# Routing per token tile inside the output projection, top-4 by match-replace, and a tenth expert-weight buffer

### Which function is being tuned?

```python
h = h + memory_cross_attention(rmsnorm(h, g_mem_q), rmsnorm(mem, g_mem_kv), w_mem_q, w_mem_kv, w_mem_o)
t = rmsnorm(h, g_ffn).reshape(-1, d)
logits = t @ w_router + b_router
top_v, top_i = lax.top_k(logits, 4)
top_w = jax.nn.softmax(top_v, axis=-1)
gates = jnp.sum(jax.nn.one_hot(top_i, 32) * top_w[..., None], axis=1)
for e in range(32):
    gu = t @ w_gate_up[e] + b_gate_up[e]
    gate = jnp.minimum(gu[:, :1024], 7.0)
    up = jnp.clip(gu[:, 1024:], -7.0, 7.0)
    act = gate * jax.nn.sigmoid(1.702 * gate) * (up + 1.0)
    y = y + gates[:, e:e + 1] * (act @ w_down[e] + b_down[e])
```

### Which lines change?

The expert stage gets a tenth 2 MB buffer: the normalised copy of h2 and the attention's `memo` share one region of 4096 columns, which then holds the second half of the odd expert's up weights. The cross-attention's output `moT` and the transposed h2 move into `work`, so that three more first pieces can be loaded earlier. After those first pieces the refills go gate, up, down for four pairs, gate, down, up for four more, then down, gate, up. Routing goes tile by tile: the router's weights are multiplied by the gain once, the transposes and the router's products stand between parts of the output projection, ScalarE copies the transposes and squares in halves, and the top four are taken by a max, a match-replace and a comparison. The rows are gathered from h2 itself, with the reciprocal root in the one-hot matrix. The transposed gates, the output bias and the count of rounds move into the first expert, and the first gate projection begins before its bias.

```diff
-        xn = sb("xn", TT * D)
+        xm = sb("xm", SLOT)
+        xn, memo = xm[:, 0:TT * D], xm[:, TT * D:2 * TT * D]
...
-        memo = sb("memo", TT * D)
...
-        mq, moT = v3(mid, 4, SLOT, 1024), v3(mid, 4, SLOT + 3072, 1024)
+        mq, moT = v3(mid, 4, SLOT, 1024), v3(work, 4, 512, 1024)
...
-        w_up = [[slot(2, 4, 4 * D), slot(3, 4, 4 * D)], [v3(late, 4), slot(3, 4, 4 * D)]]
+        w_up = [[slot(2, 4, 4 * D), slot(3, 4, 4 * D)], [v3(late, 4), v3(xm, 4)]]
...
+        h2T = v3(work, DC, 2304, DC * S)
...
             load_gate(1, 0, 0)
             wait_filled(sp, "PV", HEADS - 1)
+            load("b_gu", bgu, dram("b_gate_up", "o e (q n) -> (o e q) n", q=4))
             load_gate(0, 1, 1)
             wait_filled(sp, "wo", 7)
-            load("b_gu", bgu, dram("b_gate_up", "o e (q n) -> (o e q) n", q=4))
             load_up(1, 0, 0)
             load_down(0, 0)
+            load_up(1, 1, 1)
             wait_filled(sp, "mq", 3)
             load_up(0, 0, 0)
+            load_up(0, 1, 1)
             wait_filled(sp, "cPV", MEM_HEADS - 1)
+            load_gate(1, 1, 1)
+            wait_filled(sp, "mo", 3)
...
             load_down(1, 0)
-            load_gate(1, 1, 1)
-            wait_filled(sp, "router", 0)
-            load_up(0, 1, 1)
-            sp.wait_ge(rounds_ready, 1)
-            more_pairs = sp.value_load(nit[0:1, 0:1], min_val=E // 2 - 1, max_val=S // SEATS * E // 2 - 1)
...
-            def single_pieces(g, p, e):
-                refill(up_full, g, load_up, 1, p, e)
+            def gate_pieces(g, p, e):
+                refill(gate_used, g + 1, load_gate, 0, p, e)
+                refill(gate_full, g + 1, load_gate, 1, p, e)
+            def up_pieces(g, p, e):
+                refill(up_used, g + 1, load_up, 0, p, e)
+                refill(up_full, g + 1, load_up, 1, p, e)
+            def down_pieces(g, e):
                 refill(down_used, g, load_down, 0, e)
                 refill(down_full, g, load_down, 1, e)
-            def double_pieces(g, p, e):
-                refill(gate_used, g + 1, load_gate, 0, p, e)
-                refill(gate_full, g + 1, load_gate, 1, p, e)
-                refill(up_used, g + 1, load_up, 0, p, e)
-            with sp.Fori(0, AHEAD) as pair:
+            with sp.Fori(0, EARLY) as pair:
                 for p in range(2):
                     g = 2 * pair + p
-                    double_pieces(g, p, (g + 2) & (E - 1))
-                    single_pieces(g + 1, 1 - p, (g + 1) & (E - 1))
-            with sp.Fori(AHEAD, more_pairs) as pair:
+                    gate_pieces(g, p, (g + 2) & (E - 1))
+                    up_pieces(g, p, (g + 2) & (E - 1))
+                    down_pieces(g + 1, (g + 1) & (E - 1))
+            with sp.Fori(EARLY, BETWEEN) as pair:
                 for p in range(2):
                     g = 2 * pair + p
-                    single_pieces(g + 1, 1 - p, (g + 1) & (E - 1))
-                    double_pieces(g, p, (g + 2) & (E - 1))
-            single_pieces(2 * more_pairs + 1, 1, E - 1)
+                    gate_pieces(g, p, (g + 2) & (E - 1))
+                    down_pieces(g + 1, (g + 1) & (E - 1))
+                    up_pieces(g, p, (g + 2) & (E - 1))
+            sp.wait_ge(rounds_ready, 1)
+            more_pairs = sp.value_load(nit[0:1, 0:1], min_val=E // 2 - 1, max_val=S // SEATS * E // 2 - 1)
+            with sp.Fori(BETWEEN, more_pairs) as pair:
+                for p in range(2):
+                    g = 2 * pair + p
+                    down_pieces(g + 1, (g + 1) & (E - 1))
+                    gate_pieces(g, p, (g + 2) & (E - 1))
+                    up_pieces(g, p, (g + 2) & (E - 1))
+            down_pieces(2 * more_pairs + 1, E - 1)
...
-                    for n in range(4):
+                    for n in range(2):
...
+            def h2T_part(i):
+                t, k = i // 2, i % 2
+                transposes("h2T", i, [(P * c, P, h_v[:, t, (4 * k + c) * P:(4 * k + c + 1) * P]) for c in range(4)])
+            for j in range(MEM_HEADS - 1):
+                out_part(j, 2)
             wait_drained(pe, "cPV", MEM_HEADS - 1)
             for n in range(3):
                 out_part(MEM_HEADS - 1, n).then_inc(fill_sem("mo", n), 1)
-            for i in (0, 1):
-                wait_drained(pe, "mo", i)
-            tile_to_T("h2T", h_v, 0)
+            for j in range(2):
+                out_part(j, 3)
+            for k in range(2):
+                wait_drained(pe, "mo", k)
+                h2T_part(k)
+            out_part(2, 3)
+            wait_drained(pe, "mo", 2)
+            h2T_part(2)
+            router = wait_bank(pe, "router")
+            def route(t, k):
+                wait_drained(pe, "h2T", 2 * t + k)
+                for c in range(4 * k, 4 * k + 4):
+                    mm = nc.tensor.matmul(router[:, t * E:(t + 1) * E], h2T[:, c, t * P:(t + 1) * P],
+                                          wr[:, c * E:(c + 1) * E], start=(c == 0), stop=(c == DC - 1))
+                return mm
+            pe.wait_ge(wr_ready, 1)
+            route(0, 0)
+            route(0, 1).then_inc(routed, 1)
             out_part(MEM_HEADS - 1, 3).then_inc(fill_sem("mo", 3), 1)
-            pe.wait_ge(loaded["w_r"], 16)
-            router = wait_bank(pe, "router")
-            for t in range(TT):
-                if t == 1:
-                    for i in (2, 3):
-                        wait_drained(pe, "mo", i)
-                    tile_to_T("h2T", h_v, 1)
-                for c in range(DC):
-                    if c % 4 == 0:
-                        wait_drained(pe, "h2T", 2 * t + c // 4)
-                    mm = nc.tensor.matmul(router[:, t * E:(t + 1) * E], aT_v[:, c, t * P:(t + 1) * P],
-                                          wr[:, c * E:(c + 1) * E], start=(c == 0), stop=(c == DC - 1))
-            mm.then_inc(fill_sem("router"), 1)
...
-            pe.wait_ge(drained[A_BANK], (Y0 + 5) // BANKS)
-            pe.wait_ge(loaded["b_gu"], 16)
-            pe.wait_ge(first_chosen, 1)
-            bias(0, 0, bank[A_BANK])
             pe.wait_ge(sel_ready, 1)
-            b = wait_bank(pe, "rank")
-            product("rank", 0, contract(b[:, 0:E], [tri[:, 0, 0:P]], [sel[:, 0, :]])
-                    + contract(b[:, E:2 * E], [tri[:, t, P:S] for t in range(TT)], [sel[:, t, :] for t in range(TT)])
-                    + contract(b[0:1, 2 * E:3 * E], [one] * TT, [sel[:, t, :] for t in range(TT)]))
-            for i in range(BANKS - 1):
+            b = wait_bank(pe, "rank", 0)
+            product("rank", 0, contract(b[:, 0:E], [tri[:, 0, 0:P]], [sel[:, 0, :]]))
+            route(1, 0)
+            wait_drained(pe, "mo", 3)
+            h2T_part(3)
...
+            def gather_first(k, t):
+                for c in range(4):
+                    mm = nc.tensor.matmul(bank[GATHER_BANK[k]][:, c * P:(c + 1) * P],
+                                          h_v[:, t, (4 * k + c) * P:(4 * k + c + 1) * P],
+                                          oh[:, t, :], start=(t == 0 and c == 0), stop=(t == TT - 1), skip_group_check=True)
+                return mm
+            wait_role(0)
+            pe.wait_ge(first_seats, 1)
+            gather_first(0, 0)
+            route(1, 1).then_inc(fill_sem("router"), 1)
+            wait_role(1)
+            gather_first(1, 0)
+            pe.wait_ge(sel_ready, 2)
+            b = wait_bank(pe, "rank", 1)
+            product("rank", 1, contract(b[:, E:2 * E], [tri[:, t, P:S] for t in range(TT)], [sel[:, t, :] for t in range(TT)]))
+            pe.wait_ge(first_seats, 2)
+            for k in range(2):
+                gather_first(k, 1).then_inc(gathered, 1)
...
-                                              xn_v[:, t, (4 * k + c) * P:(4 * k + c + 1) * P],
+                                              h_v[:, t, (4 * k + c) * P:(4 * k + c + 1) * P],
...
-            pe.wait_ge(gates_ready, 1)
-            for t in range(TT):
-                mm = nc.tensor.transpose(bank[B_BANK][0:E, t * P:(t + 1) * P], gates[:, t, :], ident)
-            mm.then_inc(gatesT_full, 1)
-            pe.wait_ge(seats_ready, 1)
-            pe.wait_ge(normed["h2"], TT)
-            for k in range(2):
-                gather(k)
-                if k == 0:
-                    pe.wait_ge(gatesT_ready, 1)
-                    pe.wait_ge(loaded["b_down"], 16)
-                    nc.tensor.matmul(bank[Y_BANK[2 * k + n]][:, :], gatesT[:, k * P:(k + 1) * P],
-                                     bdown[0:E, n * 512:(n + 1) * 512], start=True, stop=False, skip_group_check=True)
-            wait_drained(pe, "rank")
...
+            def first_gate():
+                wait_role(2)
+                for c in range(DC):
+                    if c % 4 == 0:
+                        pe.wait_ge(xg_ready, c // 4 + 1)
+                        pe.wait_ge(gate_loaded[0][c // 4], 16)
+                    for n in range(2):
```

(237 more changed lines are left out.)

85 lines of the change are left out of this document (32 added, 53 removed).

### What does the profiler show before the change?

The page is one execution under the profiler, slowest core; times in us unless marked ns, Lnnn a source line. Parts: engine busy times, 40 slices in busy tenths (PEclk is TensorE's granted clock), DMA queues, the critical chain, the costliest instruction groups (busy, mean ns, idle before and its releaser), DMA issues.

```text
span 1155.6 us, 13297 instructions
## 1 busy us (share of the span) xinstructions
PE 1100.5 (95%) x5254; PEld 480.6 (42%) x5254; DVE 242.5 (21%) x643; ACT 166.6 (14%) x337; POOL 4.9 (0%) x13
## 2 busy tenths in 40 slices
PE   8999999899999999999999999999999999999986
PEld 4878747534343434343434343433333333333421
DVE  1337523411111111112111111111111111111102
ACT  1315503300110101010101010101010101010101
POOL 0000100000000000000000000000000000000000
PEclk9999999999999999999999999999999999999998
DMA  9355235579999999999999999999999999999995
GB/s 370 165 236 238 83 140 225 221 303 430 427 428 428 431 428 426 399 430 428 428 429 429 427 429 428 429 428 428 429 429 429 428 429 428 428 429 428 429 428 215
DMA packets 32018, 433.97 MB, mean 376 GB/s; under 512 B 3808, under 2 KB 4192, under 8 KB 6272
## 3 DMA queue, kind: packets, MB, share of 16 engines
q1 hardware_dynamic: 31424, 431.63, 88.3%
q10 hardware_dynamic: 576, 2.10, 0.5%
HBM read 432.66 MB, written 1.05 MB: 375 GB/s over the span
## 4 chain that ended last, share of the span: by engine, by line
PE 70%; DMA 22%; DVE 5%; issue 1%; SPq 1%; ACT 0%; DVEq 0%; ACTq 0%
PE bank L781 42%; DMA mid<-in_w_gate_up 16%; PE bank L478 11%; DMA slots<-in_w_gate_up 4%; PE bank L794 4%; PE bank L730 3%; PE bank L752 3%; DVE work L1212 1%; DVE work L1210 1%; DVE work L1209 1%; DMA slots<-in_w_rest 1%; PE bank L827 1%; PE bank L668 1%; PE bank L467 1%; PE bank L679 1%
## 5 line engine op out<-in xcount | busy, mean ns | idle before, releaser
L781 PE MATMUL bank<-slots,work 128*64 128x512 f32 x2304 | 511.6, 594 | 11.0 <-DMA slots<-in_w_gate_up 11.0
L781 PEld LDWEIGHTS bank<-slots,work 128*64 128x64 f32 x2304 | 160.1, 137 | 342.1 <-issue 309.0
L1200 DVE TENSOR_SCALAR work<-bank 128x512 f32<-128x512 f32 x32 | 22.1, 692 | 490.5 <-PE bank L781 490.5
L781 PE MATMUL bank<-mid,work 128*64 128x512 f32 x512 | 114.2, 594 | 4.3 <-DMA mid<-in_w_gate_up 4.3
L1209 DVE TENSOR_SCALAR work<-bank 128x512 f32<-128x512 f32 x32 | 22.1, 692 | 235.0 <-PE bank L781 235.0
L794 PE MATMUL bank<-work 64*128 64x512 f32 x264 | 70.2, 628 | 0.7 <-ACT work L1414 0.7
L781 PEld LDWEIGHTS bank<-mid,work 128*64 128x64 f32 x512 | 36.1, 137 | 79.9 <-issue 67.1
L730 PE MATMUL bank<-memo,aug 128*64 128x512 f32 x256 | 66.6, 598 | 0.0
L752 PE MATMUL bank<-work,xn 128*128 128x128 f32 x512 | 64.2, 280 | 0.6 <-DVE work L1151 0.6
L752 PEld LDWEIGHTS bank<-work,xn 128*128 128x128 f32 x512 | 61.3, 196 | 1.6 <-DVE work L1151 0.8
L781 PE MATMUL bank<-gains_late,work 128*64 128x512 f32 x256 | 57.7, 592 | 0.4 <-DMA gains_late<-in_w_gate_up 0.4
(11 more groups left out here) (189 smaller groups left out, 623.6 us busy)
## 6 DMA issues: line engine op xcount, KB each, us to landing
slots<-in_w_gate_up SPq DMA_DIRECT2D x80, 2048.0 KB, 22.5
slots<-in_w_down SPq DMA_DIRECT2D x64, 2048.0 KB, 18.9
mid<-in_w_gate_up SPq DMA_DIRECT2D x32, 2048.0 KB, 22.8
gains_late<-in_w_gate_up SPq DMA_DIRECT2D x16, 2048.0 KB, 29.3
slots<-in_w_qk SPq DMA_DIRECT2D x1, 4096.0 KB, 26.2
slots<-in_w_mem_kv SPq DMA_DIRECT2D x1, 4096.0 KB, 14.3
slots<-in_w_o SPq DMA_DIRECT2D x1, 4096.0 KB, 22.3
slots<-in_w_rest SPq DMA_DIRECT2D x1, 2720.0 KB, 16.5
```

The costliest lines, as they stand in the source:

```text
L781: mm = nc.tensor.matmul(b[64 * n:64 * n + 64, :], lhsT(c), w[c // 4][:, c % 4, n * 512:(n + 1) * 512], start=(first and c == 0), stop=(c = ...
L1200: V.tensor_scalar(zg, bank[A_BANK][:, :], LIMIT, None, ALU.min).then_inc(gate_ready, 1)
```

### What were the times without the change?

| What | Value |
|---|---|
| time, median of 3 (lowest to highest) | 1157.72 us (1157.38 to 1159.33) |
| the profiled execution | 1157.57 us, span 1155.6 us |
| PE busy | 1100.5 us, 95% of the span |
| chain that ended last, by engine | PE 70%, DMA 22%, DVE 5% |
| DMA moved | 433.97 MB, mean 376 GB/s |
| pieces of 2 MB loaded | 192 |
| DMA rate in 190 to 205, 205 to 215, 215 to 225 us | 141, 13, 374 GB/s |
| DMA rate in 225 to 235, 235 to 245, 245 to 255 us | 258, 231, 428 GB/s |
| DMA rate from 600 to 1100 us | 428 GB/s |
| matmuls with the output bias before the first expert (L770) | 2 x 1.98 us |

### What was predicted before the run?

The prediction took the stream of weight loads to bound the expert stage's end. Its terms, -8.5 us (earlier first gate projection), -4.9 us (one piece fewer) and -2 us (no gap), sum to -15.4 us: 1142.3 us, range 1137 to 1149 us.

### Faster or slower?

The edit saved 1.0% of the run time.

The changed kernel took 1148.42 us (median of 4, 1147.54 to 1149.96) against 1157.62 us for the kernel before in the same set, 9.2 us less. The estimated ratio is 0.9899, with a 95% interval from 0.9867 to 0.993; that would be 11.7 us (8.1 to 15.4), and the quotient of the two medians, 0.992, lies inside the interval. The forecast was 1142.3 us.

A forecast was written before the change was run, and what follows sets the result against it.

The forecast's parts named there:

- The bound: Expert stage: its end follows the weight loads, by time of the first refill, pieces still to come and gaps in the stream.
- The tenth buffer and the refill orders: Expert stage's load stream: one piece fewer after the first refill, -4.9 us; no stall at about the eighth expert, -2 us.
- The start of the first refill: Output projection to first gate projection: shorter routing stretch, with six output parts moved into the cross-attention's queue, -8.5 us net.
- strongest way to a slower result: First expert waits for transposed gates and output bias, frees buffers late, gaps of some 10 us: about 1161 us; slower 0.04.
- That TensorE does not swallow the gain: End of the expert stage: TensorE alone stays about 10 us ahead of the loads, so the gain remains.

### Why was the prediction right in direction and too large?

The change was forecast to win 15.4 us by three terms: the first refill of a weight buffer 8.5 us earlier, one piece fewer to load behind it (4.9 us), and no gap where the order of refills changes (2 us). In the two profiled executions the end came 9.8 us earlier, 9.2 us by the medians: inside the stated range of 1137 to 1149 us, but only by 0.6 us.

**The bound was the right one, and it is the main cause of the outcome.** The end follows the stream of weight loads. The first refill came 6.65 us earlier (231.27 instead of 237.92 us), and from it to the landing of the last up piece the stream took 888.6 instead of 891.8 us, 3.3 us less: together 9.9 us, and the span fell by 9.8 us. With routing and first expert as changed but nine buffers and the old orders the ratio to the kernel before was 0.9959 instead of 0.9899. So buffer and orders are worth some 7 us, and the earlier start, less what the first expert gives back, the rest (2.6 us in that kernel's trace). That trace, with the first refill at about the same time (230.90 us), took 7.7 us longer behind it, though TensorE sets the pace for two thirds of that run. A pair takes 55.8 us on TensorE and 58.7 us by loads, so the loads fall behind by some 3 us with each pair, and a lead in loading shows only at the end, when it is used up. The Trainium skill, HBM Reference, Specifications (TRN2), says that a core which streams alone reaches about 425 GB/s; the trace agrees, with 428 GB/s.

**The tenth buffer and the refill orders: right.** One piece is 4.9 us. The 339 GB/s from 475 to 485 us in the kernel before became 439 and 433 GB/s in the two halves of that window; with nine buffers and the old orders put back, 216 GB/s stood in its first half again.

**The start of the first refill: right in direction, 6.65 us instead of 8.5 us.** This is one mis-sized term, 1.85 us of the miss of 5.5 us in the traces. The forecast let six parts of the output projection move behind the last cross-attention product; by the traces it was four (24 output instructions behind it instead of 16, two to a part). From about 205 us on TensorE has 20 of them in one run of 8.75 us, where the kernel before had 14 in 6.17 us, and from the start of that run to the first gate projection it is still 22.3 us, against 27.5 us before. With both tiles routed after the whole projection the first refill came 5.6 us later, at 236.91 us, and the ratio was 0.9937; 2.0 us of that were the half clock in the gathers (6.25 instead of 4.25 us), so the interleaving by itself makes at most 3.6 us of it. The gates and output bias had to move out too: put back before the first gate projection they cost the whole gain (ratio 0.9995, first refill at 244.81 us), in part as TensorE then ran at half clock. The 6.65 us are also those of one favourable execution: with the same routing code TensorE's clock fell in this stretch in other runs, and the first refill came at 232.57 us (bias behind the down projection) and at 235.80 us (bias left out, where 2.9 us of the delay were there before routing began).

**The first expert: a term that the sum lacked.** The forecast took the stream behind the first refill to be free of new gaps; only its strongest way to a slower result named gaps at the first expert, of some 10 us in all. The sum would have had 884.9 us from the first refill to the last up piece (891.8 - 4.9 - 2), and it was 888.6 us, 3.7 us of the miss. The windows show it: up to 265 us the stream falls some 2.1 MB short of 428 GB/s behind the first refill, where the kernel before fell 0.7 MB short, and the 1.4 MB between them are 3.3 us. The stream stands still near 254 us (16 GB/s from 254 to 255 us), since the first down buffer is refilled 22.9 us behind the first refill instead of 18.6 us, and four pieces take only 19.6 us. With nine buffers and the old orders the gap was about the same (288 and 354 GB/s from 250 to 260 us, here 311 and 360). The remaining 0.4 us isn't assigned.

**Several delays make that gap, and how they share it is not settled.** The traces put the 4.3 us by which the first down buffer is late to three places. The down projection starts 17.4 us behind the first refill (248.68 - 231.27) instead of 14.75 us (252.67 - 237.92); without the output bias it started 15.7 us behind it, so the bias makes 1.7 us of this, which leaves about 1.0 us to the gate bias and the count of rounds that now stand behind and inside the gate projection. From its start to the refill it takes 5.5 instead of 3.9 us, as it ran at half clock. The kernel before had only 1.0 us to spare there (19.6 - 18.6), so the gap stays open when one delay goes. Without the bias the buffer came free 21.35 us behind the first refill, and the stream took 889.1 us. With both tiles routed after the whole projection the code of the first expert was that of the changed kernel, its down projection ran at full clock, the buffer came free 21.25 us behind the first refill, and the stream took 888.1 us. So neither the bias nor the clock opens the gap alone. But with the buffer some 1.6 us sooner the stream gained at most 0.5 us, so something else holds it there too, which no run shows. More delay does cost: with the four largest chosen by comparisons and a scan, as before, that down projection took 9.19 us, the buffer came free 24.6 us behind the first refill, and the stream took 891.2 us. With the bias behind the down projection it took 892.7 us, as the gap moved to the next gate buffer.

**That TensorE does not swallow the gain: right.** The forecast had TensorE some 10 us ahead of the loads; in the profile after, its products of the expert stage wait 10.0 us for weights in all (6.1 + 2.3 + 1.2 + 0.4).

**The choice by match-replace** took 1.12 us instead of 1.86 us for a tile. Its share of the earlier start was not isolated: in the one run with the selection of before the clock also fell, and the router's first products stood 1.6 us later.

### To carry to other kernels

Where loads are only slightly slower than compute (58.7 against 55.8 us for a pair here), the end can be set by the first refill, the pieces still to come and every gap in the stream, even while compute sets the pace for most of the run; count those three, not the busy shares. Work that is moved out of the way of the first refill into the first tile of the loop also delays the buffers that this tile frees: compare the time at which each is freed with the time that the pieces ahead of it take. A delay that one removes from one buffer may come back at the next, as it did here with the bias behind the down projection.

### What was unexpected of the hardware?

TensorE's clock fell to half (1.2 of 2.4 GHz) at different places, also where the routing code was the same. In the kernel before it fell in the first gather (0.71 of the full clock from 225 to 230 us), behind a window in which TensorE was busy for 2.46 of 5 us. In the changed kernel it stayed at 1.00 through the whole routing and fell at about 248 us (0.84 and 0.82 in the two windows from 245 to 255 us), with TensorE recorded busy for 4.95 us of the first of these windows and 5.00 us of the second, and it cost 1.5 us in the first down projection (8.62 instead of 7.09 us). With the same routing code it fell earlier when the output bias stood behind the down projection (0.68 from 225 to 230 us) and when it was left out (0.82 and 0.84 in the two windows from 225 to 235 us). The Trainium skill, TensorE: Matmul & The Clock Gate, Part 1, says that a gate sets the clock by how busy the array has been, at half or full rate; the two rates agree with the rows. Why the clock fell at 248 us, where the rows have TensorE busy, no run here shows. A fall can cost more than the wait ahead of it: with gates and bias ahead of the first gate projection TensorE waited 2.40 us for the gates and 0.46 us for their copy, and at the lower clock eight bias instructions took 6.53 us, of which four took 1.98 us at full clock, and the gate projection 9.29 instead of 7.09 us.
